# Prompt attention: one output bank for both head groups, three banks for transposes, value products two tiles behind

### What is the reference?

```python
def block(i):                       # nsa_prompt: 8 blocks of 128 queries
    ...
    return gate_sum(gb, *nsa_attend(qb, q_pos, kc, vc, ks, vs, kwb, vwb, kw_pos, tbl))
...
p_cmp = masked_softmax(s, dist >= 0)
o_cmp = jnp.einsum('bgrqn,bngd->bqgrd', p_cmp.astype(vc.dtype), vc)
...
o_slc = jnp.einsum('bgrqm,bgqmd->bqgrd', p.astype(vg.dtype), vg)
...
o_win = jnp.einsum('bgrqk,bkgd->bqgrd', p.astype(vw.dtype), vw)
...
def gate_sum(gates, o_cmp, o_slc, o_win):
    return gates[:, :, 0] * o_cmp + gates[:, :, 1] * o_slc + gates[:, :, 2] * o_win
```

### What was edited?

The compressed product is made once, and all products of a block are summed in bank 6. For that the 128-column value operand of group 0 becomes [values of group 0, zeros] and that of group 1 [zeros, values of group 1]: GpSimd copies the values of group 0 over the token-major keys, which are not read again after they were stored, and writes zeros into the two 64-column parts between, for both dense branches. ScalarE copies bank 6 to `featT` in one copy per block where it made two, and the first product of the next block waits for that copy. Bank 7 becomes a third bank for the transposes of the prompt, so a transpose waits for the copy of the tile three before it and not two. The value product follows two tiles behind the transposes and not one.

```diff
--- before.py
+++ after.py
@@ -224,8 +224,20 @@
 DRAINED_D = {k: n + 1 for n, k in enumerate(DRAIN_D)}
 DRAINED_A = {k: n + 1 for n, k in enumerate([k for k in UNIT if k not in DRAINED_D])}
 KEY = list(UNIT)
-OUT_AFTER = {(i, g): max(u for k, u in PUNIT.items() if k[0] == "t" and GROUPS[k[1]] in ((i, BOTH, 0), (i, g, 2)))
-             for i in range(NT) for g in range(KVH)}
+U_T = min(u for k, u in UNIT.items() if k[0] == "t")
+
+
+def turn_bank(u):
+
+    return 4 + u % 2 if u < U_T else (4, 5, 7)[(u - U_T) % 3]
+
+
+def turn_free(u):
+
+    return u - 2 if u < U_T else U_T - 1 if u < U_T + 3 else u - 3
+
+
+OUT_AFTER = {i: max(u for k, u in PUNIT.items() if k[0] == "t" and GROUPS[k[1]][0] == i) for i in range(NT)}
 
 
 def build(nc, A, out):
...
@@ -568,7 +580,7 @@
             for m in range(KD):
                 if m == 2:
 
-                    sp.wait_ge(s["o_ev"], 2 * NT)
+                    sp.wait_ge(s["o_ev"], NT)
                     for i in range(NT + 1):
                         load_x(xt[:, i, :], i).then_inc(s["x2_in"], 16)
                     sp.dma_start(gB[:, :], A["norm2"].to_broadcast([P, D])).then_inc(s["gain2_in"], 16)
@@ -739,10 +751,10 @@
                 assert u == nturn[0]
                 nturn[0] += 1
                 if u >= 2:
-                    wait_drained(pe, KEY[u - 2])
+                    wait_drained(pe, KEY[turn_free(u)])
                 for at, n, srcap in parts:
                     m = srcap.free_size()
-                    mm = turn_tile(bank[4 + u % 2][0:m, at:at + n], srcap, n)
+                    mm = turn_tile(bank[turn_bank(u)][0:m, at:at + n], srcap, n)
                 mm.then_inc(s["turn_fill"], 1)
 
 
@@ -885,19 +897,19 @@
                 i, g, br = GROUPS[n]
                 pt = probT[PUNIT[("t", n, x)] % NPT]
                 wait_drained(pe, ("t", n, x))
-                if x == 0 and i >= 1:
-                    if br == 1 and g == 0:
-                        pe.wait_ge(s["o_ev"], 2 * i - 1)
-                    elif br == 0:
-                        pe.wait_ge(s["o_ev"], 2 * i)
+                o = bank[6]
                 if br == 0:
-                    pe.matmul(bank[6], vcBD, pt, start=False, stop=True)
-                    mm = pe.matmul(bank[7], vcBD, pt, start=True, stop=False)
+                    mm = pe.matmul(o, vcBD, pt, start=False, stop=False)
                 else:
+                    first = x == 0 and (g, br) == ORDER[0]
+                    if first and i == 0:
+                        pe.wait_ge(s["v_pad"], 4)
+                    elif first:
+                        pe.wait_ge(s["o_ev"], i)
                     kt = x if br == 1 else i + 1 - g_width(n) // P + x
-                    vc = 256 * br + P
-                    mm = pe.matmul(bank[6 + g], kvtok[:, kt, vc:vc + P], pt, start=(br == 1 and g == 0 and x == 0),
-                                   stop=(br == 2 and g == 1 and x == len(g_tiles(n)) - 1))
+                    vc = 256 * br + P * g
+                    mm = pe.matmul(o, kvtok[:, kt, vc:vc + P], pt, start=first,
+                                   stop=((g, br) == ORDER[-1] and x == len(g_tiles(n)) - 1))
                 mm.then_inc(s["probT_used"], 1)
 
             for m, r, scored, tiles in steps():
@@ -911,10 +923,11 @@
                     else:
                         pe.wait_ge(s["cmp_scaled"], GROUPS[n][0] + 1)
                         turn(("t", n, x), [(P * r, P, pcmp[:, r].rearrange("p g n -> p (g n)")) for r in range(GQ)])
-                    if pend:
-                        p_values(*pend.pop())
+                    if len(pend) == 2:
+                        p_values(*pend.pop(0))
                     pend.append((n, x))
-            p_values(*pend.pop())
+            for n, x in pend:
+                p_values(n, x)
 
 
             def unit_chunk(par, nk, mH, mL, n, ready):
@@ -1109,7 +1122,7 @@
                 nturn[0] += 1
                 sc_.wait_ge(s["turn_fill"], u + 1)
                 for dst, srcfn in copies:
-                    op = sc_.copy(dst, srcfn(bank[4 + u % 2]))
+                    op = sc_.copy(dst, srcfn(bank[turn_bank(u)]))
                 op.then_inc(s["turn_drain"], 1)
 
             def drain_pages(b_):
@@ -1215,11 +1228,10 @@
                 sc_.activation(prob(n, r)[:, 0:w], p_scores(n, r)[:, 0:w], ACT.Exp,
                                bias=nmax[:, job % 4:job % 4 + 1], scale=-1.0, accum_out=psums[q % 4][:, r:r + 1]).then_inc(s["exp_done"], 1)
 
-            def out_half(i, g):
-
-                gp = slice(HD * g, HD * g + HD)
-                sc_.wait_ge(s["probT_used"], OUT_AFTER[i, g] + 1)
-                sc_.copy(featT[gp, 4:8, P * i:P * i + P], bank[6 + g][gp, :].rearrange("p (r t) -> p r t", r=GQ)
+            def out_tile(i):
+
+                sc_.wait_ge(s["probT_used"], OUT_AFTER[i] + 1)
+                sc_.copy(featT[:, 4:8, P * i:P * i + P], bank[6].rearrange("p (r t) -> p r t", r=GQ)
                          ).then_inc(s["o_ev"], 1)
 
             def round_w(w, par, nk):
@@ -1246,9 +1258,9 @@
                     else:
                         nturn[0] += 1
                     for o, last in OUT_AFTER.items():
-                        if last == pu - 1:
-                            out_half(*o)
-            out_half(NT - 1, 1)
+                        if last == pu - 2:
+                            out_tile(o)
+            out_tile(NT - 1)
 
 
             def square(base, i):
@@ -1263,7 +1275,7 @@
             sc_.wait_ge(s["stores"], 16 * STORES)
             for k in range(KD):
                 if k == 4:
-                    sc_.wait_ge(s["o_ev"], 2 * NT)
+                    sc_.wait_ge(s["o_ev"], NT)
                 sc_.copy(fH[:, k, :], featT[:, k, :]).then_inc(s["mixH_done"], 1)
             for m in range(KD):
                 if m >= 1:
@@ -1836,6 +1848,14 @@
 
 
             pool.wait_ge(s["qbd_done"], 1)
+            pool.wait_ge(s["stores"], 16 * STORES)
+            for br in (1, 2):
+                c = 256 * br
+                pool.tensor_copy(kvtok[:, 0:NT, c:c + HD], kvtok[:, 0:NT, c + P:c + P + HD]).then_inc(s["v_pad"], 1)
+            for br in (1, 2):
+                c = 256 * br
+                pool.wait_ge(s["v_pad"], br)
+                pool.memset(kvtok[:, 0:NT, c + HD:c + HD + P], 0.0).then_inc(s["v_pad"], 1)
             pool.wait_ge(s["cmpw_used"], 8)
             pool.memset(pcmp, 0.0).then_inc(s["prob_zero"], 1)
             pool.wait_ge(s["probT_used"], PUNIT[("P", 2, 1)] + 1)
```

More of the change, by code:

```diff
@@ L388, in build @@
             "late_zero turn_fill turn_drain page_in0 page_in1 page_in2 page_in3 cmpw_in0 cmpw_in1 cmpw_in2 cmpw_used cmp_ev posr_in "
-            "gate_mm gate_ev qbd_done score_mm score_in exp_done sum_read cmp_scaled turn_drain_d probT_used keys_used out_done rec_done scaled o_ev k_split q_split prob_zero "
+            "gate_mm gate_ev qbd_done score_mm score_in exp_done sum_read cmp_scaled turn_drain_d probT_used keys_used out_done rec_done scaled o_ev v_pad k_split q_split prob_zero "
             "x2_in mixH_done mixL_done raw_in0 raw_in1 wH_done wL_done unit_mm back_ev back_turn x_add "
```

### Where does the old version spend its time?

The page is one execution under the profiler, slowest core; times in us unless marked ns, Lnnn a source line. Parts: engine busy times, 40 slices in busy tenths (PEclk is TensorE's granted clock), DMA queues, the critical chain, the costliest instruction groups (busy, mean ns, idle before and its releaser), DMA issues.

```text
span 1639.2 us, 22913 instructions
## 1 busy us (share of the span) xinstructions
PE 1506.8 (92%) x8812; PEld 1358.8 (83%) x8812; DVE 737.7 (45%) x1512; ACT 478.9 (29%) x978; POOL 140.8 (9%) x212
## 2 busy tenths in 40 slices
PE   4899996897889999899889999999999999999994
PEld 3899985555656666599789999999999999999994
DVE  4259844113987766422342334142332424334167
ACT  3211212423766665521331111121111111111112
POOL 1000202303422120000020000000000000000002
PEclk7999998998999999989889999999999999999997
DMA  7631202650000000141001022020211202022013
GB/s 198 155 71 52 57 1 77 183 166 1 1 1 1 1 0 1 34 163 39 27 26 42 20 62 58 23 69 17 65 37 46 71 11 71 20 62 58 24 39 122
DMA packets 140217, 89.09 MB, mean 54 GB/s; under 512 B 33314, under 2 KB 135289, under 8 KB 140033
## 3 DMA queue, kind: packets, MB, share of 16 engines
q1 hardware_dynamic: 137617, 78.74, 16.7%
q0 software_dynamic: 2496, 8.88, 2.1%
HBM read 78.85 MB, written 13.19 MB: 56 GB/s over the span
## 4 chain that ended last, share of the span: by engine, by line
PE 81%; DVE 9%; issue 3%; ACT 3%; DMA 1%; SPq 1%; POOL 1%; DVEq 0%; ACTq 0%; POOLq 0%
PE psA L926 17%; PE psC L926 17%; PE psB L926 17%; PE psD L899 6%; PE psC L613 5%; PE psA L655 4%; PE psB L655 4%; PE psC L655 3%; PE psD L613 2%; PE psA L777 1%; DVE small L1568 1%; DVE wide L1617 1%; DVE ybuf L1443 1%; PE psD L833 1%; PE psA L879 1%
## 5 line engine op out<-in xcount | busy, mean ns | idle before, releaser
L1634 DVE TENSOR_TENSOR wL<-wraw,wH 128x1024 fp32r<-128x1024 f32 (+1 forms) x140 | 100.5, 718 | 224.3 <-ACT wH L1230 224.1
L1230 ACT CAST wH<-wraw 128x1024 fp32r<-128x1024 f32 (+1 forms) x140 | 90.2, 648 | 203.1 <-PE psC L926 95.1
L899 PE MATMUL psD<-probTb,kvtok 128*128 128x512 f32 x264 | 138.1, 606 | 6.2 <-ACT probTb L1112 6.2
L926 PE MATMUL psA<-fH,wH 128*128 128x352 f32 x416 | 139.7, 336 | 3.6 <-DVE fL L1670 3.2
L926 PE MATMUL psA<-fL,wH 128*128 128x352 f32 x416 | 136.2, 327 | 0.0
L926 PE MATMUL psA<-fH,wL 128*128 128x352 f32 x416 | 135.9, 327 | 0.0
L926 PE MATMUL psB<-fH,wH 128*128 128x352 f32 x416 | 134.5, 323 | 1.2 <-DVE fL L1686 1.2
L926 PE MATMUL psC<-fH,wH 128*128 128x352 f32 x416 | 134.2, 322 | 0.0
L926 PE MATMUL psB<-fH,wL 128*128 128x352 f32 x416 | 133.5, 321 | 0.0
L926 PE MATMUL psC<-fL,wH 128*128 128x352 f32 x416 | 133.4, 321 | 0.0
L926 PE MATMUL psB<-fL,wH 128*128 128x352 f32 x416 | 133.3, 321 | 0.0
(11 more groups left out here) (342 smaller groups left out, 3572.1 us busy)
## 6 DMA issues: line engine op xcount, KB each, us to landing
wraw<-in_w_gu SPq DMA_DIRECT2D x44, 512.0 KB
wraw<-in_w_down SPq DMA_DIRECT2D x88, 128.0 KB
zraw<-in_w_in SPq DMA_DIRECT2D x12, 512.0 KB
xa<-in_x_prompt SPq DMA_DIRECT2D x8, 512.0 KB, 9.5
pages<-in_cache_cmp_kv SPq DMA_DIRECT2D x32, 128.0 KB, 2.3
xt<-in_x_prompt SPq DMA_DIRECT2D x8, 512.0 KB, 6.4
out_y_prompt<-featT SPq DMA_DIRECT2D x8, 512.0 KB, 2.6
out_new_win_sample<-in_cache_win_kv POOLq DMA_DIRECT2D x1, 4064.0 KB, 22.8
```

The lines of the kernel that those rows point to most:

```text
L899: mm = pe.matmul(bank[6 + g], kvtok[:, kt, vc:vc + P], pt, start=(br == 1 and g == 0 and x == 0), stop=(br == 2 and g == 1 and x == len(g_ ...
L926: mm = pe.matmul(bank[3 * par + n][:, 0:cw], wt[:, par, k, :], mv[:, k, at:at + cw], start=(k == 0 and mv is mH and wt is wH), stop=(k == ...
L1230: sc_.copy(wH[:, par, 0:nk, :], wraw[:, par, 0:nk, :]).then_inc(s["wH_done"], 1)
L1634: dve.tensor_tensor(wL[:, par, 0:nk, :], wraw[:, par, 0:nk, :], wH[:, par, 0:nk, :].bitcast(F32), ALU.subtract).then_inc(s["wL_done"], 1)
```

### What were the times without the change?

| what | value |
|---|---|
| time, median of 3 runs | 1640.33 us (1640.19 to 1642.03) |
| profiled execution | 1641.22 us, its span 1639.2 us |
| granted TensorE clock, mean | 0.963 |
| PE busy | 1506.8 us (92%) |
| DVE busy | 737.7 us (45%) |
| ACT busy | 478.9 us (29%) |
| POOL busy | 140.8 us (9%) |

### What was expected?

The prediction took TensorE to bound prompt attention, busy 273.6 of 299 us. Its terms summed as 1640.3 - 6 (dropped products) - 3 (distance) = 1631.3 us; it predicted 1631.5 us, range 1627 to 1636.

### Did it help?

Change in run time: -0.46%.

The changed kernel takes 1632.78 us (median of ten runs, 1628.01 to 1639.71), the kernel before 1640.49 us (ten runs, 1638.8 to 1643.74). The ratio is 0.9954, with a 95% interval of 0.994 to 0.9968: faster by 7.5 us, between 5 and 10.

The account below looks back on a forecast made before the run.

Parts of the forecast that it names:

- Dropped products: Prompt attention, TensorE's order: eight compressed products removed at 0.85 us each, 6.8 us, counted as 6 us after early-block waits.
- The distance: Prompt attention: value products two tiles behind skip 6 us of waits for ScalarE's copy; half kept, 3 us.
- a TensorE arriving sooner would wait longer for exponentials: Prompt attention: ScalarE and VectorE still set when scores come free, 8.9 us in later blocks; half the 6 us returns.
- The third bank: Prompt transposes: a third bank adds nothing by itself, since no transpose waits for a bank, only for scaled values.
- The single output bank: Block boundaries: a block's first product waits for the single output copy, which ScalarE starts early enough; counted 0.
- GpSimd's padding: Before the prompt attention stage: GpSimd's two copies and two fills run while it is idle; no cost.
- The strongest way to the slower side: Seven block boundaries stall about 2 us each, plus lower clock: 14 us or more back, about 1645 us; slower 0.03.
- the forecast's smaller term: Prompt attention: the gain kept from moving value products two tiles behind the transposes, 3 us.

### Why the total came out right and two of its terms did not

The forecast was 1631.5 us, range 1627 to 1636, faster; measured were 1632.8 us, a ratio of 0.9954 (0.994 to 0.9968).

**The main cause.** Value products two tiles behind the transposes take ScalarE's copy of the turned tile out of TensorE's way. With the change whole but the products one tile behind, the ratio is 1.0002 (0.9989 to 1.0015), with two transpose banks 1.0003 (0.9985 to 1.002): no gain that can be told from zero, although the eight products are gone in both. With the old kernel moved to two tiles behind and nothing else changed it is 0.9978 (0.9963 to 0.9993), a gain of 3.6 us. With the change whole and eight products of zeros put back it is 0.9962 (0.9945 to 0.9978), most of the whole change's 0.9954. So the distance carries most of the gain. That the dropped products add to it, and only where it is there, is read from the traces; the times alone do not settle how much they add (0.0008, inside the intervals). The stretches of prompt attention, one execution each: 301.27 us before, 301.27 with one tile behind and the rest of the change, 295.46 with the distance alone, 295.31 with the change whole and the products put back, 291.08 with all. With an estimate of the clock's share taken off they are 292.5, 292.5, 288.6, 288.5 and 285.5 us: 3.9 us for the distance and 3.1 for the products on top. The distance alone works in the first blocks (65.94 us before and 61.89 with it, from the first compressed scores to those of the fourth block), and the products in the late ones.

**Dropped products, forecast at 6 us: over-priced, and taken as independent.** Each takes TensorE 0.85 us, that was right. The step that failed is that a product removed from the busiest engine's order shortens the path, with little coming back. At one tile behind the time saved turned into wait for ScalarE. In the third block the wait for the turned tile grew from 1.35 to 2.21 us, just the 0.86 us that the product had covered. At two tiles behind, putting eight products of zeros back lengthened the stretch by 4.2 us (291.08 to 295.31, about 3 of it without the clock's share) and the median by 2.4 us (1.3 by the ratios), not by 6.8 and not by the 6 of the forecast. The loss is in the first blocks: from the compressed scores of the first to those of the fourth, 62.08 us with the zeros and 62.12 us without, while a late block became shorter by the whole product (45.94 against 45.07 us). In that early stretch TensorE still waits for tiles that VectorE has to scale, and the wait grew as the product went (1.77 us against 0.99 at one transpose). Forty such products cost 30.2 us, 0.75 each; the thirty-two beyond the first eight cost 27.8 us, 0.87 each, the full price on average.

**The distance, forecast at 3 us: right alone, too small together.** Alone it gave 3.6 us by its ratio. With the rest of the change there, the dropped products and three transpose banks, it gave about 7.9 us (1.0002 against 0.9954). The forecast added two terms that share one slack; their errors, one too high and one too low, met in the sum. That the sum, 9 us, came within 1.5 us of the 7.5 measured is luck in part. The forecast that a TensorE arriving sooner would wait longer for exponentials did not come true: those waits were 7.7 + 6.0 us before, 7.5 + 6.1 with the distance alone, 7.1 + 6.4 with all. The waits for VectorE did grow, though only with the products dropped as well: those for the scaled tiles of the dense branches were 4.3 us before, 4.4 with the distance alone and 6.1 with all.

**The third bank, forecast at nothing.** The argument was that no transpose waits for a bank in the profile before. That row was true of a kernel in which the value product took the wait first. With two tiles behind and two banks, transposes wait 2.1 us for a bank in the old kernel and 4.2 us in the changed one. The time without the third bank is a ratio of 0.9971 (0.9957 to 0.9986), which overlaps the whole change's; its share, between nothing and a few us, stays open. The traces speak for the small end: six of the seven intervals between the blocks' compressed scores, all but one with a clock dip on one side alone, differ by 0.86 us in sum, and TensorE's waits in the stretch sum to 23.9 us without the third bank and 24.6 with it. It brings nothing measurable without the distance (1.0002). The Trainium skill, Perfetto Trace Analysis, section Matmuls, says that independent matmul groups should rotate through different banks so that one group's evacuation overlaps the next group's matmuls. With products two tiles behind the trace agrees, as the 4.2 us of waits for a bank are gone with the third one. With products one tile behind, three banks should have helped by that rule; the waits for the copy were 7.9 us against 7.6 with two banks, because what waited was the reader of the copy and not the writer of the bank.

**The single output bank, forecast at nothing: right.** No value product waits for the output copy in the changed kernel. It depends on the distance too: one tile behind, four block boundaries waited 0.33 us each.

**GpSimd's padding, forecast at nothing: right.** It runs from 316.7 to about 319.6 us, over 75 us ahead of the stage, between work that left GpSimd idle.

**The strongest way to the slower side** was a stall of 2 us at each block boundary from the single bank. It did not come; the four stalls seen with one tile behind sum to 1.3 us.

### What carries over to other kernels?

When work is dropped from the busiest engine, look at what it stood in front of: if the next instruction waits for another engine's copy, the saved time can become wait until the consumer is moved further behind. Price such changes as a pair, by a run of each alone and both. A row that shows no wait for a resource holds only for the order that was profiled; move the first waiter and the wait may appear at the next one.

### What did the runs show of the hardware?

ScalarE's copy out of a bank costs by columns and hardly by rows. Two copies of 64 rows by 64 columns took 207 to 208 ns. In the kernel before, the sixteen output copies of 64 rows by 512 columns took 577 to 583 ns each, and after the change the eight of 128 rows took 585 to 593 ns, so joining two halves took one whole copy away: ScalarE's busy time in the stretch fell from 190.94 to 186.07 us. The Trainium skill, ScalarE: Activation LUTs, section What ACT_TABLE_LOAD costs, gives 186 ns and 0.833 ns per column for an ACTIVATE instruction with immediate scale and bias; an estimate by it is 612 ns for 512 columns. The trace agrees with the price per column (581 - 207 ns over 448 columns is 0.83), and the copies of 512 columns took 3 to 6% less than the estimate.

Dips of the granted clock move between executions and blur the profile. In the kernel before, 620 to 630 us had a granted clock of 0.62 and then 0.70 of full speed in halves of 5 us, a mix of its two levels of 2.4 and 1.2 GHz. Ahead of it TensorE was busy throughout for 40 us and then, from 615 to 620 us, idled for 1.27 us, all at 1.00. After the change that stretch was at 1.00, and 485 to 495 us, at 1.00 before, was at 0.83. The block around the first of these dips took 52.18 us, and 48.90 after the change with one product of 0.87 us less, so the dip cost some 2.4 us by this estimate, close to the forecast's smaller term of 3 us, and the ten runs of the changed kernel span 12 us. Stretches free of dips, such as a late block of 45.94 us with the eight products put back and 45.07 us without them, tell small effects better than the span does.
